# A hybrid decoder step on one core: gate columns of the input weights in the memory of the merge weights, sample inputs kept on chip

**Trace summary.** The page is one execution under the profiler, slowest core; times in us unless marked ns, Lnnn a source line. Parts: engine busy times, 40 slices in busy tenths (PEclk is TensorE's granted clock), DMA queues, the critical chain, the costliest instruction groups (busy, mean ns, idle before and its releaser), DMA issues.

```text
span 3362.6 us, 52567 instructions
## 1 busy us (share of the span) xinstructions
PE 3030.4 (90%) x21380; PEld 2053.9 (61%) x21380; DVE 2441.7 (73%) x4401; ACT 816.0 (24%) x1158; POOL 1227.1 (36%) x867
## 2 busy tenths in 40 slices
PE   4999983899999088759999999999999999999995
PEld 2666652677778055536666666666666666666663
DVE  5323323289888688848888888888888888888886
ACT  4212212111121144323222222222222222222221
POOL 0000000222221000026666666666565555555563
PEclk8999995999999599979999999999999999999998
DMA  7210125576765389999899899999899989989983
GB/s 222 72 51 26 46 82 192 170 232 205 226 205 163 100 220 226 215 282 336 320 325 324 318 327 317 317 326 320 321 340 318 325 315 328 320 319 326 321 304 140
DMA packets 472882, 827.13 MB, mean 246 GB/s; under 512 B 242120, under 2 KB 270064, under 8 KB 469168
## 3 DMA queue, kind: packets, MB, share of 16 engines
q1 hardware_dynamic: 362048, 421.07, 38.8%
q0 software_dynamic: 110592, 402.70, 34.6%
HBM read 741.56 MB, written 83.30 MB: 245 GB/s over the span
## 4 chain that ended last, share of the span: by engine, by line
PE 52%; DMA 2%; DVE 1%; POOL 0%; SPq 0%; issue 0%; ACT 0%; DVEq 0%; POOLq 0%
PE experts_ps L1682 27%; PE experts_ps L1669 25%; DMA ahead_ut<-in_uT 1%; DVE ahead_room L1793 0%; POOL ahead_room L1760 0%; SPq L1616 0%; DMA ahead_room<-in_v_rows,experts_place 0%; DVE experts_ul L1773 0%; DVE ahead_room L1834 0%; ACT experts_uh L1702 0%; DVE experts_hl L1867 0%; DVE experts_hf L1859 0%; DVE experts_yg L1798 0%; DVE ahead_room L1810 0%; DVE experts_vl L1778 0%
## 5 line engine op out<-in xcount | busy, mean ns | idle before, releaser
L1754 POOL DMA_INDIRECT ahead_room<-in_u_rows,experts_place x384 | 561.9, 1463 | 361.8 <-DVE experts_dot L1793 273.1
L1669 PE MATMUL experts_ps<-ahead_xh,experts_uh 128*128 128x352 f16 x2048 | 642.1, 314 | 33.5 <-DVE experts_ul L1773 33.5
L1754 POOL DMA_INDIRECT ahead_room<-in_v_rows,experts_place x384 | 511.4, 1332 | 388.6 <-DVE experts_yg L1798 299.7
L1669 PE MATMUL experts_ps<-ahead_xl,experts_uh 128*128 128x352 f16 x2048 | 641.9, 313 | 0.0
L1682 PE MATMUL experts_ps<-experts_hh,experts_vh 128*128 128x352 f16 x2048 | 640.0, 313 | 2.1 <-DVE experts_vl L1778 2.1
L1669 PE MATMUL experts_ps<-ahead_xh,experts_ul 128*128 128x352 f16 x2048 | 641.9, 313 | 0.0
L1682 PE MATMUL experts_ps<-experts_hl,experts_vh 128*128 128x352 f16 x2048 | 640.0, 313 | 0.0
L1682 PE MATMUL experts_ps<-experts_hh,experts_vl 128*128 128x352 f16 x2048 | 640.0, 313 | 0.0
L1798 DVE SCALAR_TENSOR_TENSOR experts_yg<-ahead_room,experts_hs,experts_yg 128x1024 f32<-128x1024 f32 x384 | 469.7, 1277 | 1.7 <-DMA ahead_room<-in_v_rows,experts_place 1.6
L1793 DVE CUSTOM_DVE_ANT_0 ahead_room<-ahead_room,experts_xg 128x1024 f32<-128x1024 f32 x384 | 450.1, 1219 | 17.3 <-DMA ahead_room<-in_u_rows,experts_place 17.2
L1726 ACT ACTIVATE experts_act_a<-experts_ps 128x704 f32<-128x704 f32 x128 | 96.9, 757 | 1290.4 <-PE experts_ps L1669 1290.4
(11 more groups left out here) (250 smaller groups left out, 4323.8 us busy)
## 6 DMA issues: line engine op xcount, KB each, us to landing
finish_wq<-in_wq SPq DMA_DIRECT2D x36, 2048.0 KB, 11.2
ahead_ut<-in_uT SPq DMA_DIRECT2D x128, 512.0 KB, 8.2
ahead_room<-in_v_slices SPq DMA_DIRECT2D x128, 512.0 KB, 6.7
experts_g<-scratch_g SPq DMA_DIRECT2D x128, 352.0 KB, 5.7
scratch_g<-ahead_room SPq DMA_DIRECT2D x10, 4096.0 KB
project_piece<-in_w_in SPq DMA_DIRECT2D x30, 512.0 KB, 4.9
scratch_z<-project_gates SPq DMA_DIRECT2D x9, 1024.0 KB, 4.5
finish_gates<-scratch_z SPq DMA_DIRECT2D x9, 1024.0 KB
```

Of the source, the lines that this page charges most:

```text
L1669: mm = pe.matmul(ps[:, 2 * (e % 2) + c, 0:CH], w[:, e % 2, k, :], x[:, k, c * CH:(c + 1) * CH], start=k == 0 and j == 0, stop=k == KT - 1 ...
L1754: pool.indirect_dma_start(fetched[:, slot], None, u_rows if q < HALF else v_rows, bass.IndirectOffsetOnAxis(ap=place[:, b, k:k + 1], axis= ...
```

**Timings so far.**

| | us |
|---|---|
| time, median of 3 runs (lowest to highest) | 3366.58 (3365.78 to 3367.41) |
| the profiled execution: its own time / span of its trace | 3364.36 / 3362.6 |
| TensorE matmul / VectorE / ScalarE busy in the span | 3030.4 / 2441.7 / 816.0 |
| 394 to 490 us: TensorE busy, granted clock as a share of full speed | 96.00, 1.00 |
| 490 to 514 us: TensorE busy, granted clock | 0.41, 0.58 |
| 514 to 546 us: TensorE busy, granted clock | 17.43, 0.50 |
| 546 to 600 us: TensorE busy, granted clock | 24.90, 0.69 |

**Computes.**

```python
q, k, v, cu, cv, ga, gc = split_in(xp @ w_in[i])         # 512+128+128+512+512+1024+1024 columns
cv = layer_norm(cv, c_ln_g[i], c_ln_b[i])
ya = attn_prompt(q, k, v, attn_sinks[i], bias_p, mask_p) # windowed attention, blocks of 128
yc = chunk_prompt(cu, cv, c_ws[i], c_bs[i])
...
mix = jax.nn.sigmoid(ga) * (ya @ wa) + jax.nn.sigmoid(gc) * (yc @ wc)
x1 = layer_norm(ALPHA * x + mix @ wo, l1g, l1b)
```

**Modification.** The gate columns of the split input weights (columns 1792 to 3839) no longer have tensors of their own: they lie in the tensors of the merge weights. In block 8 the gate jobs 4 to 7 run first, and then, under jobs 0 to 3, the first 8 of 16 merge tiles are loaded over the gate columns and split. Pieces are now one tile, in four slots, which share memory with the first stage's bias and gates. The sample stage takes z from the first stage's ring, and cache keys, bias, sinks and constants are loaded during the first stage. The store of block 8's gates comes ahead of the store of its z.

```diff
+TAKEN = 8
 def project_and_mix_stage(nc, a, weights, carry):
+    GATES = QW + 2 * KVW + 2 * CW
-        wh, wl = s.sb("wh", [P, KT, IN_W], F16), s.sb("wl", [P, KT, IN_W], F16)
+        wh, wl = s.sb("wh", [P, KT, GATES], F16), s.sb("wl", [P, KT, GATES], F16)
+        gate_h, gate_l = (t[:].rearrange("p (k h) d -> p k h d", h=2) for t in (weights.high, weights.low))
+        xt = carry.columns
+        z = carry.z
+        weights.piece = carry.staged
+        gates = carry.staged[:, 2:4].rearrange("p s o d -> p (s o d)")
+        bias = carry.staged[:, 0:2].rearrange("p s o d -> p (s o d)").rearrange("p (h t) -> p h t", h=HEADS)
+        def jobs_of(n):
+            return (4, 5, 6, 7, 0, 1, 2, 3) if n == NB else range(JOBS)
+        def columns_of(low, k, c0, c1):
+            if c0 < GATES:
+                return (wl if low else wh)[:, k, c0:c1]
+            half, at = divmod(c0 - GATES, D)
+            return (gate_l if low else gate_h)[:, k, half, at:at + c1 - c0]
...
# SyncE, project
+                    if n == 2:
+                        carried()
+                    if n == NB:
+                        sp.wait_ge(x_ready, NB + 1)
+                        sp.dma_start(xt[:], a.cache_kT).then_inc(carry.loaded, 16)
+                        sp.wait_ge(biased, NB)
+                        weights.load(sp, 0)
+                        weights.load(sp, 1)
+                        sp.wait_ge(gates_ready, n + 1)
+                        sp.dma_start(a.z[n + 1, :, ZG:ZW], gates).then_inc(gates_stored, 16)
+                        sp.wait_ge(gates_stored, 16 * (n + 1))
+                        for j in range(2, TAKEN):
+                            weights.load(sp, j)
...
# TensorE, project: the mixing of block n-1 stands behind the at-th job
+                    for at, job in enumerate(jobs_of(n)):
...
# ScalarE, project, block NB (the loop before it now ends with block NB-1)
+                gate(NB, 0)
+                gate(NB, 1)
+                exponentials(NB - 1)
+                gate(NB, 2)
+                gate(NB, 3)
+                act.drain().then_inc(gates_ready, 1)
+                act.wait_ge(full[JOBS - 1], NB + 1)
+                weights.split_high(act, 0)
+                weights.split_high(act, 1)
+                queries(NB)
+                weights_columns(NB - 1, 0)
+                weights_columns(NB - 1, 1)
+                for j in range(2, 6):
+                    weights.split_high(act, j)
+                chunk_gates(NB)
+                attended(NB - 1)
+                for j in range(6, TAKEN):
+                    weights.split_high(act, j)
# VectorE, project, block NB
+                maxima(NB - 1)
+                gmlp(NB - 1)
+                softmax(NB - 1)
+                weights.split_low(dve, 0)
+                weights.split_low(dve, 1)
+                columns(NB - 1)
+                for j in range(2, 5):
+                    weights.split_low(dve, j)
+                keys_and_values(NB)
+                weights.split_low(dve, 5)
+                normalized(NB)
+                for j in range(6, TAKEN):
+                    weights.split_low(dve, j)
 class SplitWeights:        # slots: a parameter in place of 2
+        if j >= self.SLOTS:
+            sp.wait_ge(self.ready, j - self.SLOTS + 1)
 def mix_sample_stage(nc, a, weights, carry):
+        za = carry.z[:, NB % 3]
+        ckT = carry.columns
+        bias, sink, ident, ws, tril, bs = carry.bias, carry.sink, carry.ident, carry.ws, carry.tril, carry.bs
# SyncE, smix: of its loads cv and vnew are left, and the merge tiles 8 to 15
+                for j in range(TAKEN, TAKEN + weights.SLOTS):
+                    weights.load(sp, j)
                 sp.dma_start(cv[:], a.cache_v).then_inc(loaded, 16)
                 sp.dma_start(vnew[:], ...).then_inc(loaded, 16)
+                for j in range(TAKEN + weights.SLOTS, weights.PIECES):
+                    weights.load(sp, j)
...
# ScalarE, smix
-                weights.split_high(act, 0)
-                weights.split_high(act, 1)
-                act.wait_ge(loaded, 16 * n_loads)
                 ...
-                weights.split_high(act, 2)
+                weights.split_high(act, TAKEN)
+                weights.split_high(act, TAKEN + 1)
                 act.wait_ge(maxed, 1)
...
# VectorE, smix
-                weights.split_low(dve, 0)
-                weights.split_low(dve, 1)
-                dve.wait_ge(loaded, 16 * n_loads)
+                dve.wait_ge(carry.loaded, 16 * n_carried)
                 ...
-                weights.split_low(dve, 2)
+                weights.split_low(dve, TAKEN)
                 dve.wait_ge(scores_full, 1)
...
 def build(nc, a):
+        weights = SplitWeights(nc, stack, a, "early_w", 0, EARLY, 1, 4)
+        with ExitStack() as inner:
+            carry = Carry(nc, inner)
+            project_and_mix_stage(nc, a, weights, carry)
+            mix_sample_stage(nc, a, weights, carry)
         finish_stage(nc, a, weights)
```

More of the change, by code:

```diff
@@ L138, in inverse_deviation, with project_and_mix_stage @@
     pool.tensor_tensor(rstd[:rows, :], mv[:rows, 1:2], power[:rows, :], ALU.pow).then_inc(rstd_ready, 1)
-def project_and_mix_stage(nc, a):
+def project_and_mix_stage(nc, a, weights, carry):
     PIECE, SLOTS, RING = W_PIECE, 4, 3
@@ L159, in project_and_mix_stage @@
         power = s.sb("power", [P, 1])
-        bias = s.sb("bias", [P, HEADS, 2 * P])
         sink, table = s.sb("sink", [P, HEADS]), s.sb("table", [BUCKETS, HEADS])
-        ident, tril = s.sb("ident", [P, P]), s.sb("tril", [P, P])
+        ident, tril = carry.ident, carry.tril
         ws, bs = s.sb("ws", [P, CG, P]), s.sb("bs", [P, CG])
@@ L198, in mixed, with all_columns @@
             return 0 < n <= NB
+        def jobs_of(n):
[5 more added lines that the diff above has]
+            return (gate_l if low else gate_h)[:, k, half, at:at + c1 - c0]
+        def all_columns(low, j):
+            return columns_of(low, slice(0, KT), j * PIECE, (j + 1) * PIECE)
         with nc.Block() as block:
@@ L207, in _, with carried @@
             def _(sp):
+                def carried():
+                    for dst, src in ((carry.bs, a.bs_sample), (carry.sink, a.sink_sample), (carry.ws, a.ws_sample)):
+                        sp.dma_start(dst[:], src).then_inc(carry.loaded, 16)
+                    for q in range(4):
+                        for r in range(REP):
+                            row = q * 32 + r * NEW
+                            sp.dma_start(carry.bias[row:row + NEW, :, :],
+                                         bass.AP(a.rev.tensor, r * P * TOEP + P - 1,
+                                                 [[TOEP - 1, NEW], [REP * P * TOEP, GROUPS], [1, P + NEW]])).then_inc(carry.loaded, 16)
                 def load_x(n):
@@ L240, in _ @@
                         sp.dma_start(a.v_prompt, z[:, n % RING, ZKV + KVW:ZU]).then_inc(outs_stored, 16)
+                    if mixed(n):
+                        sp.wait_ge(ycT_read, n)
+                        sp.wait_ge(ya_read, n)
+                        sp.dma_start(a.yT[:, :, (n - 1) * P:n * P], yt[:]).then_inc(y_stored, 16)
                     if n == NB:
@@ L245, in _ @@
                         sp.dma_start(a.z[n + 1, :, 0:ZG], z[:, n % RING]).then_inc(outs_stored, 16)
[L246 to L251, removed]
+                    else:
+                        sp.wait_ge(gates_ready, n + 1)
+                        sp.dma_start(a.z[n + 1, :, ZG:ZW], gates).then_inc(gates_stored, 16)
                 sp.wait_ge(gates_stored, 16 * (NB + 1))
@@ L259, in project @@
                     slot, r, bank = n % 2, rows_of(n), job % 4
-                    if job == 0:
-                        pe.wait_ge(x_ready, n + 1)
-                    if job >= 4:
+                    pe.wait_ge(x_ready, n + 1)
+                    if n == NB:
+                        pe.wait_ge(read[job if job >= 4 else job + 4], n if job >= 4 else n + 1)
+                    elif job >= 4:
                         pe.wait_ge(read[job - 4], n + 1)
@@ L270, in project @@
                         for k in range(KT):
-                            for j, (w, x) in enumerate(((wh, xh), (wh, xl), (wl, xh))):
-                                mm = pe.matmul(ps[:, bank, o:o + r], w[:, k, c:c + P], x[:, slot, k, :r],
+                            for j, (low, x) in enumerate(((False, xh), (False, xl), (True, xh))):
+                                mm = pe.matmul(ps[:, bank, o:o + r], columns_of(low, k, c, c + P), x[:, slot, k, :r],
                                                start=k == 0 and j == 0, stop=k == KT - 1 and j == 2)
@@ L277, in project @@
                         for k in range(KT):
-                            for j, (x, w) in enumerate(((xh, wh), (xh, wl), (xl, wh))):
-                                mm = pe.matmul(ps[:r, bank, o:o + c1 - c0], x[:, slot, k, :r], w[:, k, c0:c1],
```

(110 more changed lines are left out.)

2 lines of the change are left out of this document (removed).

**Outcome.** Run time went down by 0.84%.

| | before | after |
|---|---|---|
| time, median (lowest to highest) | 3366.99 us (3365.78 to 3370.52, 4 runs) | 3340.51 us (3333.44 to 3343.31, 4 runs) |
| profiled execution: its own time / span | 3364.36 / 3362.6 us | 3333.44 / 3331.7 us |

The ratio of the times is 0.9916, 95% interval 0.9903 to 0.9928: about 0.8% faster.

The account below looks back on a forecast made before the run. One chain was taken to set the end: last projection block, gates store, then a mostly waiting sample stage. Stage 63.5 to 33 us saves 30.5, less 5.5 for later opening and barriers: 25 us, so 3342 us, range 3334 to 3351.

Parts of the forecast that it names:

- 25 us of gain: Whole kernel: 30.5 us saved in the sample stage less 5.5 us for opening later and one more barrier set.
- the new stage: Sample stage, opening to the next stage's first transfer: forecast 33 us in place of 63.5, 30.5 us less.
- the later opening: End of the first stage: normalized values come last, so the sample stage opens about 4.5 us later.
- the barriers: One more set of barriers was forecast to cost about 1 us.
- scores: Start of the sample stage: with inputs on chip, scores stand about 4 us after it opens.
- first weight piece: Sample stage, after the 4 us for scores: first of the smaller merge weight pieces costs some 3 us more.
- the chain to the end of attention: Sample stage, from scores to attention (524.8 to 544.6 before): claimed to stay at 20 us.
- the tail: Sample stage, end of attention to next stage: shrinks from 15.4 to about 6 us, half the weights being already split.
- The rival: Last projection block: weight splits queued ahead of attention's copies idle TensorE over 25 us, giving 3368 us; slower 0.02.

**Why the prediction was right.**

The main cause of the outcome is that the sample stage stopped waiting: at its start for its inputs and for a weight piece, and at its end for merge weights. From its opening, which is its first transfer, to the opening of the next stage it took 31.6 us in place of 63.5 us. With the sample inputs loaded after the opening again, and nothing else undone, the kernel took 3352.24 us instead of 3339.67; with all merge weights in the sample stage again, and nothing else undone, 3350.56; with both, 3365.84, against 3368.30 before.

The traces show where each part acts. The table divides the time from the store of block 7's gates, a mark ahead of all that was changed in the last block, to the opening of the next stage; each row is one profile.

| us | mark to opening | opening to VectorE's scores | scores to end of attention | end of attention to next opening |
|---|---|---|---|---|
| before | 53.1 | 28.2 | 19.9 | 15.4 |
| after | 56.5 | 6.1 | 19.9 | 5.6 |
| after, but sample inputs loaded late | 56.5 | 20.9 | 19.9 | 5.7 |
| after, but merge weights loaded late | 56.5 | 6.0 | 19.9 | 16.7 |
| after, but both late | 56.5 | 20.7 | 19.9 | 16.7 |

So late inputs lengthen only the start and late weights only the end. By these marks the inputs are worth 14.8 to 15.0 us and the weights 10.9 to 11.1 us, whether or not the other part is there, and the two together 25.9 of 28.6 us. By the times it is 12.6 to 15.3 us, 10.9 to 13.6 us and 26.2 of 28.6 us; that wider spread does not show in the changed stretch.

- The forecast was 3342 us, from 25 us of gain. Medians of two sets are 3340.51 and 3339.67 us, a gain of 26.5 and 28.6 us. In the changed stretch itself the gain was 28.5 to 28.6 us, so the sum came out about 3.5 us short: 1.4 us in the new stage (33 us forecast, 31.6 measured) and 2.1 us in what was taken off for the later opening and the barriers (5.5 us forecast, 3.35 measured). That the first set's 26.5 us lies closer to 25 is luck.
- The new sample stage was put together as 4 + 3 + 20 + 6 = 33 us: scores, first weight piece, the chain to the end of attention, the tail. Measured in the first profile of the changed kernel: TensorE's scores were done about 2.6 us after the opening, the wait for the piece and its split took until 6.1 us, so 3.5 us more; the chain took 19.9 us and the tail 5.6 us. Together 31.6 us.
- The chain from scores to attention was forecast to stay at 20 us, and it did: TensorE's granted clock was 0.50 in it before and after. TensorE had paused 10.7 us (489.23 to 499.9) instead of 24.1 us (490.4 to 514.5) ahead of it, and had fallen to the lower level (1.2 GHz) in either case. The Trainium skill, page "TensorE: Matmul & The Clock Gate", section "What's actually happening", gives 1.2 GHz as the clock of an idle engine; the trace agrees: with TensorE idle since 489.23 the granted clock was 0.50 from 494.5 us to the opening, and it stayed at 0.50 in the stage.
- The term that was mis-sized is the later opening. Forecast: 4.5 us for the normalized values now standing last, and 1 us for one more set of barriers. Measured from the store of block 7's gates, the opening moved from 53.13 us to 56.48 us, 3.35 us in all. The forecast started from the 4.2 us of normalization and did not take off what it displaced: before, 0.7 us passed from TensorE's last matmul (ended at 490.41: it is busy for 0.41 us from 490 on, and then not until the sample stage) to the last store (491.10), with ScalarE's last gate in it; after, 4.3 us (489.23 to 493.54), so 3.6 us more.
- No row of the kernel before prices a set of barriers, and the 1 us was not found at this opening: from the last store to the opening it was 5.4 us before and 5.3 us after. The added set stands at the end of the sample stage. From the end of the last split to the next opening it was 1.4 us before and 1.8 us in all five profiles of changed kernels, so it can have cost some 0.45 us, and that is in the tail's 5.6 us.
- The rival, TensorE held idle in the last block by more than 25 us by splits queued ahead of the copies it waits for, did not come about. From the store of block 7's gates at 442.40 to its last matmul's end at 489.23 TensorE was busy without a gap, 46.83 us of 46.83, and the granted clock stayed at 1.00.

These rows of the kernel before show how its tail hung on the weights, and the last gate of its first stage. SyncE's queue:

```profile
443.36 0.33 SPq L251 DMA_DIRECT2D scratch_z<-project_gates  x1
...
511.80 37.77 SPq L560 DMA_DIRECT2D smix_piece<-in_w_merge  x6
549.70 0.61 SPq L633 DMA_DIRECT2D scratch_yT<-smix_yt  x1
```

ScalarE's timeline:

```profile
490.45 0.59 ACT L377 ACTIVATE project_gates<-project_ps 64x512 f32<-64x512 f32 x1 [4.12 <-PE project_ps L279]
...
544.71 0.38 ACT L702 ACTIVATE smix_yt<-smix_ps 128x256 f32<-128x256 f32 x1 [9.44 <-PE smix_ps L675]
544.99 3.70 ACT L564 ACTIVATE early_w_high<-smix_piece 128x2048 f16<-128x2048 f32 x2
554.35 1.91 ACT L564 ACTIVATE early_w_high<-smix_piece 128x2048 f16<-128x2048 f32 x1 [5.66 <-DMA smix_piece<-in_w_merge]
```

VectorE's timeline:

```profile
546.92 4.49 DVE L568 SCALAR_TENSOR_TENSOR early_w_low<-smix_piece,early_w_high 128x2048 f16<-128x2048 f32 x2 [9.33 <-ACT early_w_high L564]
556.29 2.29 DVE L568 SCALAR_TENSOR_TENSOR early_w_low<-smix_piece,early_w_high 128x2048 f16<-128x2048 f32 x1 [4.87 <-ACT early_w_high L564]
```

The sample rows were ready when ScalarE had copied them, at 545.1. Two weight pieces stood behind that copy in ScalarE's program and were split from 544.99 on. The last load needed the slot of the first of them, which VectorE began to finish at 546.92, so it was issued at 549.2 and its own split began at 554.35 on ScalarE and ended at 558.58 on VectorE, 1.4 us before the next stage. The store of the sample rows was issued at 549.70, because in SyncE's program it stood behind six weight loads that together held the queue for 37.77 us, 35.3 us of it waiting for slots. The Trainium skill, page "DMA: Bandwidth & Descriptors", section "Anatomy of one DMA — SWDGE (gpsimd) path", says that a wait for a semaphore is done by the issuing sequencer ahead of dispatch; SyncE's queue agrees here, as a wait for a slot held all that stood behind it. The late store did not set the end: SyncE waited 5.0 us for it to land, until about 555.3, before the last split was done. After the change the copy ends at about 525.4 and the store goes out at 525.39.

What stays open: the 2.5 us that remain with both parts undone (ratio to before 0.9988, interval 0.9979 to 0.9998). In the changed stretch they are 2.75 us, and the table divides them: a start shorter by 7.5 us, an end longer by 1.4 us and an opening later by 3.35 us. At the start the piece ahead of the scores is one tile in place of two, and it is loaded ahead of all inputs but z in place of behind all of them; VectorE waited 1.26 us for it instead of 8.25 us. Whether the size, the four slots or the order of loads does this was not tried. Nor was it found why the stretch behind the sample stage took from 2801.2 to 2808.3 us in five profiles of changed kernels, against 2802.7 us in the one of before. One difference was the same in all five: in the finish stage TensorE waited 4.4 to 4.7 us for a query weight where it had waited 2.8 us.

**What to carry to other kernels.**

At a stage border, ask of every transfer behind the barrier whether its bytes exist, or are on chip already, ahead of it. Here a stage of 63.5 us held a chain of 20 us. A tensor that is dead early in the last block of a stage is room for the next stage's weights, if the jobs that read it are moved to the front of that block; take off the price of what this moves to the end, here 3.35 us. And look at what stands in a queue behind a load that waits for a slot: a store that is ready waits with it. Here that store was 4.6 us late and cost nothing, because the last splits ended later still; what set the end was that the last load waited for a slot whose split stood behind the attention in ScalarE's program.

**What the runs showed of the hardware.**

- The changed stretch was steady to 0.2 us between two profiles of the changed kernel (88.12 and 87.97 us from mark to mark), while whole executions of the same kernel ranged from 3333.44 to 3343.31 us in one set. A mark ahead of the change and one behind it tell more of a 1% change than the spans do.
- With the sample inputs loaded behind the opening again, the 16 small bias transfers (8.5 KB each) took 5.65 us to issue, 0.35 us each, with 2 MB of weight pieces and some 2 MB of other inputs ahead of them. The last was issued by 512.2 and VectorE was released at 517.28, about 5 us later. The 16 DMA engines were busy all the time while they were issued (share 1.00, 370 GB/s from 506.5 to 512.3) and little in those 5 us (0.28, 25 GB/s).
